# Moving the gate-table stores from SyncE's DMA queue to ScalarE's in a fused transformer kernel

**Trace summary.** How to read it: one execution, slowest core, us unless ns; L and a number is a source line. 1 busy time by engine, 2 the same in 40 slices (tenths; PEclk the granted TensorE clock), 3 DMA queues, 4 the chain that set the end, 5 groups by cost and what they waited for, 6 DMA issues and landing times.

```text
span 3692.3 us, 54725 instructions
## 1 busy us (share of the span) xinstructions
PE 3524.6 (95%) x21345; PEld 3031.6 (82%) x21345; DVE 2061.6 (56%) x4243; ACT 1487.7 (40%) x2664; POOL 730.6 (20%) x645
## 2 busy tenths in 40 slices
PE   7999999989999999999998999999999979999997
PEld 5787887879899999999996568868888756777886
DVE  3253344677887557888884563284333246547443
ACT  3233324336666663333334462263112345436222
POOL 0000000008999884443330000000000000000000
PEclk8999999999999999999998999999999979999998
DMA  6224323469888999999993011101121211221232
GB/s 227 97 81 148 103 97 123 158 217 303 272 294 284 324 310 358 376 360 365 373 364 111 29 35 58 63 7 58 58 66 62 91 57 46 75 69 36 95 99 91
DMA packets 219679, 594.50 MB, mean 161 GB/s; under 512 B 17824, under 2 KB 101408, under 8 KB 216096
## 3 DMA queue, kind: packets, MB, share of 16 engines
q1 hardware_dynamic: 159312, 405.84, 31.8%
q0 software_dynamic: 36864, 134.23, 10.2%
q10 hardware_dynamic: 23248, 50.92, 3.7%
HBM read 530.11 MB, written 60.82 MB: 160 GB/s over the span
## 4 chain that ended last, share of the span: by engine, by line
PE 88%; DVE 5%; ACT 3%; DMA 2%; issue 2%; ACTq 0%; POOL 0%; DVEq 0%; SPq 0%
PE bank L787 64%; PE bank L1016 14%; PE bank L1108 3%; PE bank L983 2%; PE bank L1094 2%; PE bank L811 1%; PE bank L865 1%; DMA WR<-in_weights 1%; DMA rows<-in_urows,rk 1%; PE bank L898 0%; DVE WL L1601 0%; PE bank L970 0%; DVE OF L2297 0%; DVE SrowA L2151 0%; DVE X L2300 0%
## 5 line engine op out<-in xcount | busy, mean ns | idle before, releaser
L1601 DVE TENSOR_TENSOR WL<-WR,WH 128x1024 fp32r<-128x1024 f32 x512 | 631.4, 1235 | 838.5 <-ACT WH L1200 787.5
L1200 ACT ACTIVATE WH<-WR 128x1024 fp32r<-128x1024 f32 x512 | 536.7, 1057 | 739.3 <-PE bank L1016 303.7
L787 PE MATMUL bank<-H2h,WH 128*128 128x512 f32 (+1 forms) x1624 | 580.4, 357 | 4.5 <-DVE H2l L1629 4.5
L787 PE MATMUL bank<-H2h,WL 128*128 128x512 f32 (+1 forms) x1624 | 575.7, 354 | 0.0
L787 PE MATMUL bank<-H2l,WH 128*128 128x512 f32 (+1 forms) x1624 | 575.3, 354 | 0.0
L787 PE MATMUL bank<-Hh,WH 128*128 128x384 f32 (+1 forms) x1440 | 522.1, 363 | 13.8 <-DVE WL L1601 13.8
L787 PE MATMUL bank<-Hh,WL 128*128 128x384 f32 (+1 forms) x1440 | 508.3, 353 | 0.0
L787 PE MATMUL bank<-Hl,WH 128*128 128x384 f32 (+1 forms) x1440 | 507.8, 353 | 0.0
L734 POOL TENSOR_SCALAR hotB<-iota,KT 128x128 f32<-128x128 f32 x384 | 396.9, 1045 | 3.2
L1016 PE MATMUL bank<-ah,WH 128*128 128x384 f32 x1024 | 345.3, 337 | 6.5 <-issue 3.6
L787 PEld LDWEIGHTS bank<-H2h,WH 128*128 128x128 f32 x1624 | 309.1, 190 | 49.9 <-issue 7.7
(11 more groups left out here) (349 smaller groups left out, 5562.0 us busy)
## 6 DMA issues: line engine op xcount, KB each, us to landing
WR<-in_weights SPq DMA_DIRECT2D x498, 512.0 KB, 3.8
WR<-in_vrows SPq DMA_DIRECT2D x128, 512.0 KB, 6.6
gelu_by_expert<-geU ACTq DMA_DIRECT2D x128, 192.0 KB, 5.1
gates_by_expert<-tab SPq DMA_DIRECT2D x24, 1024.0 KB, 9.5
geV<-gelu_by_expert SPq DMA_DIRECT2D x32, 768.0 KB, 9.2
Gt<-gates_by_expert SPq DMA_DIRECT2D x14, 1536.0 KB, 12.8
x_kept<-X ACTq DMA_DIRECT2D x2, 3072.0 KB, 8.6
X<-x_kept ACTq DMA_DIRECT2D x2, 3072.0 KB, 10.4
```

The costliest lines, as they stand in the source:

```text
L787: yield nc.tensor.matmul(b[0:rows, out_cols], a, r, start=n == 0, stop=n == len(pairs) - 1)
L1200: act.activation(WH[:, n % SLOTS, :, :].rearrange("p a b -> p (a b)"), WR[:, c % SLOTS, :, :].rearrange("p a b -> p (a b)"), ACT.Copy)\
L1601: v.tensor_tensor(WL[:, n % SLOTS, :, :].rearrange("p a b -> p (a b)"), WR[:, plan.splits[n] % SLOTS, :, :].rearrange("p a b -> p (a b)"), ...
```

**Starting point.**

| what | value |
|---|---|
| time, median of 3 | 3685.38 us (3685.25 to 3694.17) |
| profiled execution, its own time | 3694.17 us |
| its span in the trace | 3692.3 us |
| TensorE matmul busy | 3524.6 us, 95% |
| VectorE, ScalarE, GpSimd busy | 56%, 40%, 20% |
| mean granted TensorE clock | 0.974 |
| stretch 870 to 1400 us: TensorE busy | 514.41 of 530.00 us |
| stretch 870 to 1400 us: DMA busy share, rate | 0.89, 300 GB/s |

**Reference program.**

```python
def peer(h, w_q, sub_keys, expert_u, expert_v):
    def block(hb):
        q = (hb @ w_q).reshape(T, PEER_HEADS, 2, PEER_HALF)
        s = jnp.einsum('thpc,hpnc->thpn', q, sub_keys)
        sub_s, sub_i = lax.top_k(s, K)
...
        top_s, top_i = lax.top_k(cand, K)
        k1 = jnp.take_along_axis(sub_i[:, :, 0], top_i // K, axis=-1)
        k2 = jnp.take_along_axis(sub_i[:, :, 1], top_i % K, axis=-1)
        expert = k1 * PEER_N_KEYS + k2
        g = jax.nn.softmax(top_s.astype(jnp.float32), axis=-1).astype(hb.dtype)
        ue = expert_u[expert]
        act = jax.nn.gelu(jnp.einsum('td,thkd->thk', hb, ue), approximate=False) * g
        ve = expert_v[expert]
        return jnp.einsum('thk,thkd->td', act, ve)
```

**Modification.** The store of a completed gate buffer is issued by ScalarE, into its own DMA queue, right after the eviction that completes the buffer and a wait for that eviction. SyncE's issues of it, six chunks later, are gone. The transfer, its size and its semaphore stay.

```diff
-STORE_LAG = 6
...
-            def store_gates(tt, q):
-
-                tb = (tt * (P // 4) + q) // 4
-                sp.wait_ge(act_read, k.reading(act_read, ("g", tt, q)))
-                sp.dma_start(gates_dram[:, :, tb, :].rearrange("u p x -> p u x"),
-                             Gs[:, tb % 2, :, :].rearrange("p (u k) t -> p u (k t)", k=KPT))\
-                    .then_inc(g_stored[tb % 2], 16)
-
-            stores = {plan.chunk_at[("U", HOT_AT[tt] + q + HOT_LAG + STORE_LAG)]: (tt, q)
-                      for tt in DENSE for q in range(3, P // 4, 4)}
-
             u0, v0, early = plan.chunk_at[("U", PRELOAD_AT)], plan.chunk_at[("V", 0)], NTB * 2 // 3
             for n in range(u0):
                 load(n)
-                if n in stores:
-                    store_gates(*stores[n])
...
             for n in range(u0, v0 + 2):
                 load(n)
-                if n in stores:
-                    store_gates(*stores[n])
...
                 out_of(("g", tt, q), Gs[:, sl, :, (n % 4) * 4:(n % 4) * 4 + 4].rearrange("p k t -> p t k"),
                        lambda b: b[:, :].rearrange("p (t n) -> p t n", t=4))
+                if n % 4 == 3:
+
+                    act.wait_ge(*k.own())
+                    dma(gates_dram[:, :, tb, :].rearrange("u p x -> p u x"),
+                        Gs[:, sl, :, :].rearrange("p (u k) t -> p u (k t)", k=KPT)).then_inc(g_stored[sl], 16)
```

**After the run.** Run time went up by 0.52%.

The kernel after takes 3704.00 us (median of five, 3701.43 to 3707.52) against 3685.25 us: a ratio of 1.0052, 95% interval 1.0036 to 1.0067, or 18.8 us more. The profiled execution took 3714.36 us, 10 us over the median (that of before was 9 us over its own), so its steps are read together with a second trace of each kernel further down.

The account below looks back on a forecast made before the run. TensorE was taken to bound the expert stage; late GELU-store landings, 1.8 us per store over 24 stores, would cost 43 us against at most 10 us gained, giving 3728 us, range 3686 to 3780 us.

Parts of the forecast that it names:

- What bounds the stage: Expert stage with the gate products, about 870 to 1400 us: TensorE bounds it, 5.06 us from one GELU eviction to the next.
- what the change frees: SyncE's queue loses 24 transfers of 1 MB between weight loads, a cause of late weights: gain at most 10 us.
- The added wait and issue on ScalarE: ScalarE's wait for its own eviction and one DMA issue: under 1 us in 1.60 us idle per block, no cost.
- Where the cost arises: ScalarE's queue: the GELU store behind the 1 MB delays ScalarE's next-but-one eviction, then split and one-hot scaling; 43 us.
- the size of the landing: GELU store behind the 1 MB in ScalarE's queue: lands in 11 us, losing 1.8 us per store, 24 times, 43 us.
- a slack of 9.2 us: Landing time of the GELU store up to which TensorE loses nothing, as it wants the tiles 12.5 us after the eviction.
- an issue taken as short: ScalarE's DMA issues: the added wait and one issue together under 1 us per block; no long hold of the GELU issue counted.

**Why the prediction was wrong.**

The forecast was 3728 us, slower by 43 us, with a range of 3686 to 3780 us. The time was 3704 us: slower, but by 18.8 us, less than half.

**What bounds the stage, and what the change frees.** It said that TensorE bounds the expert stage and that SyncE's queue, freed of the store, would give back at most 10 us. TensorE does bound it. No gain is visible: in a second trace of each kernel TensorE's waits in the stage grew from 14.4 to 31.2 us.

**The added wait and issue on ScalarE.** It said that they cost nothing. With both kept and only the GELU store issued ahead of the 1 MB, the ratio to the kernel before fell from 1.0052 to 1.0024, by about 10 us; with 72 more issues, the 1 MB in four pieces, it was 1.0029. Their number isn't the main cost; whether they cost a little isn't shown.

**Where the cost arises.** It named the GELU store that stands behind the 1 MB in ScalarE's queue and the wait, two blocks later, for its landing. The pair of stores was right: issued in the other order they cost about 10 us less. ScalarE's waits for the landing did grow, from 12.7 to 46.4 us. The Trainium skill, "DMA: Bandwidth & Descriptors", section "Queues, rings and completion order", says that each SDMA engine takes a queue's descriptors in the order of its ring and goes round between the queues by packets. The trace is in line with the first of these: ScalarE was past its wait for this store 8.25 us after the issue, where the store took 5.4 us in the median before. No run here shows the second by itself.

**The first step that failed: the size of the landing.** It took 11 us for the GELU store behind the 1 MB, from separate landings of 9.5 and 5.4 us, against a slack of 9.2 us, and charged the 1.8 us between them to each of 24 stores, 43 us in all. In a second trace of the kernel after, ScalarE was past that wait 7.6 to 9.0 us after the issue in 20 of 24 cases, inside the slack, and six stores in a row left the delay against before unchanged to a tenth of a microsecond. The slack itself was right: landings of 11.43 and 11.34 us made waits of 2.00 and 1.94 us, so it is 9.4 us. Late landings cost TensorE 2.0 and 2.4 us in the two traces, not 43. A typical value near a threshold had been charged as a loss at every store.

**The second step that failed: an issue taken as short.** It gave the issue of the GELU store its usual third of a microsecond. Directly behind the 1 MB store it took 2.1 to 5.9 us in 22 of 24 cases of one trace and in 23 of 24 of the other, instead of 0.33, and up to 12.85 us where 3.5 MB were in flight on the other queue: 86.6 and 84.8 us more than usual over the stage. ScalarE stands still during this hold, a block earlier than the landing wait would stop it. Nine of TensorE's waits follow it to 0.1 us: the length of the issue less 4.2 to 4.3 us (3.54 for 7.75, 8.59 for 12.85), 13.2 us in one trace and 11.0 us in the other. It is the rows that count: with the same megabyte in 128 rows of 8 KB instead of 2048 of 512 bytes the excess fell to 6.7 us. The Trainium skill, same page, section "Issuing engines are not separate DMA queues", says that the sequencer's time to initiate a DMA "is usually small relative to the DMA itself". That held in the kernel before, with 0.33 of 5.4 us; behind a store of many rows the trace has it otherwise, with 3.40 of 8.25 us.

**What it didn't see: VectorE's order.** VectorE also selects the experts of the next token tile, and five of these top-k operations of 2.3 us stand between two weight splits on VectorE at two places. When ScalarE's split is late, the last weight split ahead of these operations is late too, and TensorE meets them with less in hand: its longest waits there went from 1.5 to 5.05 us each, and all its waits in these two gaps from 8.7 to 14.0 us. At both places ScalarE's split began when a held issue ended, before any wait for a landing. With the GELU store issued first the delay grew by 0.9 and 1.0 us there, instead of 4.1 and 4.0, and with rows of 8 KB, where the issues are short but ScalarE waits longer for landings (72.9 us), by 1.3 and 1.2 us. So the hold made this cost. Behind one of the 5.05 us waits TensorE also ran at a granted clock of 0.55 for five microseconds, an estimated 2.7 us more.

**The main cause of the 18.8 us.** It is the 1 MB store of 2048 short rows directly ahead of ScalarE's next issue in the same queue, which holds ScalarE's instructions. Taken away by order alone the ratio to before falls from 1.0052 to 1.0024 (1.0012 to 1.0036), about 10 us, and by pieces of 256 KB to 1.0029 (1.0019 to 1.0040), about 8 us. In the second pair of traces TensorE fell 21.6 us further behind over the blocks with gate stores: 16.3 us are longer waits (11.0 at held issues and late landings over the 2.1 us of before, 5.3 at the top-k gaps), 2.7 us the lower clock, and 2.6 us have no row of their own. At the preload, the 3.5 MB that SyncE loads for the V blocks, the hold isn't alone to blame: 8.59 of the 11.0 us that follow held issues in this trace stand there, but with the 1 MB in pieces, and an issue of 0.53 us, ScalarE waited 9.4 us for a landing there and TensorE still waited 4.6 us.

**What was luck.** That the kernel is slower was forecast from late landings, which cost 2 us. The sign came out right through a hold that the prediction didn't have, at the same pair of stores.

**What stays open.** Of the 9 to 12 us that the kernels with the other order and with the pieces still lose, 3 to 5 us stand at the preload, where the stores on ScalarE's queue meet 3.5 MB on SyncE's (TensorE waits 5.8 and 4.6 us there; 2.9 and 2.1 us before, where the gate store stands in SyncE's queue behind the preload). Moving the preload two chunks moved the collision, with a hold of 7.49 us in its new place, and no gain shows (3704.2 us). The rest isn't settled: from the V blocks' end to the end of the program the traces differ by 5 us among themselves (1745.8 to 1751.0 us), and one execution of the kernel before carries 8 us of steps against another. The time with the table in rows of 8 KB (3709.4 us) can't price the hold: its loads in rows of 512 bytes made the V stage 12 to 14 us longer.

**What to carry to other kernels.**

A DMA issue isn't free for an engine that computes when a store of many short rows stands ahead in its queue: keep such stores out of that queue, or issue the small urgent one first. Price a wait by how its values lie about the slack and not by a typical one: here most stores cost nothing, and a few collisions with other traffic and with another engine's long operations made the loss. Where work repeats in a cycle, compare two traces at the same point of the cycle; that shows steps where totals show only a sum.

**What the runs showed of the hardware.**

- The issue of a 192 KB store on ScalarE's queue, 0.33 us alone, took 2.1 to 5.9 us as a rule directly behind a store of 2048 rows of 512 bytes, up to 12.85 us with 3.5 MB in flight on another queue, and 0.4 to 2.0 us behind the same megabyte in 128 rows.
- After TensorE's wait of 8.59 us eight matmuls with 128 columns took 2.08 us together instead of 1.05, at a granted clock of 0.50 (the level of 1.2 GHz) from 1240 to 1245 us, and it was 0.98 in the 5 us behind. The next such group began 6.53 us later instead of 5.05: the wait cost 1.5 us more than itself. Behind a wait of 5.05 us the clock was 0.55 for five microseconds. The length of the wait alone doesn't decide it: behind two waits of 1.5 us in the kernel before, at the two top-k gaps, it was 1.00 (995 to 1000 us) and 0.68 (1170 to 1175 us).
- The same hold differs between executions of one kernel, 7.75 against 3.91 us behind the first gate store, and a difference of 4 us is enough to cross the slack.
